# The last two feature groups of an MLP, run as one joint up and down tail

**Profiler page.** The page is one execution under the profiler, slowest core; times in us unless marked ns, Lnnn a source line. Parts: engine busy times, 40 slices in busy tenths (PEclk is TensorE's granted clock), DMA queues, the critical chain, the costliest instruction groups (busy, mean ns, idle before and its releaser), DMA issues.

```text
span 1530.2 us, 18290 instructions; the slowest of 8 cores (1516.2 to 1530.2 us)
## 1 busy us (share of the span) xinstructions
PE 1200.5 (78%) x5696; PEld 502.6 (33%) x5696; DVE 748.1 (49%) x1162; ACT 685.5 (45%) x1133; POOL 169.7 (11%) x109
## 2 busy tenths in 40 slices
PE   2699993777787766569648899649999999999960
PEld 1344431222222211113223444224444444444420
DVE  7600484322223244443861134864565565466685
ACT  1334321777777777771781162782102201201343
POOL 1100000000000000000450000450000000000158
PEclk9999996989898976769878989989999999999986
DMA  9423122000000000004413470103113132131023
GB/s 139 76 35 56 28 28 59 1 1 1 1 1 1 1 1 1 1 1 146 109 32 58 60 107 1 28 17 66 28 30 54 28 49 35 28 56 28 14 83 124
DMA packets 41917, 61.66 MB, mean 40 GB/s; under 512 B 2144, under 2 KB 28000, under 8 KB 41824
## 3 DMA queue, kind: packets, MB, share of 16 engines
q0 software_dynamic: 31760, 38.28, 16.6%
q1 hardware_dynamic: 10064, 22.23, 4.4%
HBM read 90.39 MB, written 8.39 MB: 65 GB/s over the span
## 4 chain that ended last, share of the span: by engine, by line
PE 62%; DVE 12%; ACT 11%; issue 8%; DMA 4%; POOL 1%; DVEq 0%; ACTq 0%; POOLq 0%; SPq 0%
PE psall L277 50%; PE psall L274 11%; ACT arena L284 7%; DVE arena L296 6%; ACT arena L290 2%; ACT arena L286 2%; DVE arena L797 2%; DVE arena L798 2%; DVE arena L305 1%; DMA arena<-w_in 1%; POOL arena L821 1%; DMA arena<-w_mv 1%; DMA arena<-x 1%; DVE psall L296 1%; DMA arena<-mem 1%
## 5 line engine op out<-in xcount | busy, mean ns | idle before, releaser
L277 PE MATMUL psall<-arena 128*128 128x512 bf16 (+5 forms) x4432 | 964.4, 384 | 64.1 <-DVE arena L296 30.6
L277 PEld LDWEIGHTS psall<-arena 128*128 128x128 bf16 (+1 forms) x4432 | 406.2, 99 | 634.7 <-issue 214.1
L284 ACT ACTIVATE arena<-psall 128x512 f32<-128x512 f32 (+7 forms) x512 | 343.0, 689 | 409.9 <-PE psall L277 363.8
L274 PE MATMUL psall<-arena 128*128 128x512 bf16 (+3 forms) x864 | 229.0, 386 | 136.3 <-ACT arena L284 83.2
L296 DVE TENSOR_TENSOR arena<-arena 128x512 bf16<-128x512 f32 (+2 forms) x266 | 210.2, 795 | 179.3 <-ACT arena L284 159.7
L296 DVE TENSOR_TENSOR arena<-arena,psall 128x512 f32<-128x512 f32 x224 | 153.4, 687 | 33.4 <-PE psall L277 28.6
L290 ACT CAST arena<-psall 128x512 bf16<-128x512 f32 (+1 forms) x118 | 68.2, 578 | 205.9 <-PE psall L277 205.7
L274 PEld LDWEIGHTS psall<-arena 128*128 128x128 bf16 x864 | 68.6, 102 | 245.3 <-issue 214.1
L296 DVE TENSOR_TENSOR arena<-psall,arena 128x512 f32<-128x512 f32 (+2 forms) x128 | 85.2, 687 | 95.8 <-ACT arena L284 48.8
L821 POOL TENSOR_TENSOR arena<-arena 128x1024 f32<-128x1024 f32 x48 | 114.3, 2383 | 145.9 <-DVE arena L296 144.7
L286 ACT ACTIVATE arena<-arena 128x1 f32<-128x1 f32 x96 | 73.6, 767 | 107.0 <-DVE arena L300 102.5
(11 more groups left out here) (26 smaller groups left out, 204.2 us busy)
## 6 DMA issues: line engine op xcount, KB each, us to landing
arena<-x SPq DMA_DIRECT2D x32, 256.0 KB, 3.0
arena<-w_up POOLq DMA_DIRECT2D x8, 1024.0 KB, 8.6
arena<-w_down POOLq DMA_DIRECT2D x8, 1024.0 KB, 8.3
out<-arena SPq DMA_DIRECT2D x16, 512.0 KB, 2.6
arena<-w_in POOLq DMA_DIRECT2D x6, 1024.0 KB, 12.9
arena<-x POOLq DMA_DIRECT2D x16, 256.0 KB, 3.7
arena<-lnp SPq DMA_DIRECT2D x3, 1024.0 KB, 6.5
arena<-w_o POOLq DMA_DIRECT2D x2, 1024.0 KB, 10.6
```

Of the source, the lines that this page charges most:

```text
L274: S.op("pe", lambda e: e.matmul(out, lhsT, rhs, start=start, stop=stop, skip_group_check=True), reads=reads, writes=writes)
L277: S.op("pe", lambda e: e.matmul(out, lhsT, rhs, start=start, stop=stop), reads=reads, writes=writes)
L284: S.op("act", lambda e: e.activation(out, in_, func, scale=scale), reads=reads, writes=writes)
```

**Starting point.**

| what | value |
|---|---|
| time, median of 3 | 1533.39 us (1532.7 to 1534.83) |
| profiled execution: time | 1531.71 us |
| profiled execution: span of its slowest core | 1530.2 us |
| TensorE busy (matmul) | 1200.5 us, 78% |
| VectorE busy | 748.1 us, 49% |
| ScalarE busy | 685.5 us, 45% |
| GpSimd busy | 169.7 us, 11% |
| chain that ended last, by engine | PE 62%, DVE 12%, ACT 11%, issue 8%, DMA 4% |

**Task.**

```python
def sq_relu_mlp(x, w_up, w_down):            # w_up 1024 x 4096, w_down 4096 x 1024
    return jnp.square(jax.nn.relu(x @ w_up)) @ w_down
...
y = sq_relu_mlp(x, w_up[l], w_down[l])
x = layer_norm(alpha * x + y, ln3_g[l], ln3_b[l])
```

**Patch.** Feature groups 0 to 5 run as before, all of up and then all of down. Groups 6 and 7 are run together: both are computed up for token group g + 1, then `mlp_down2` takes the four tiles of token group g, accumulates the 8 matmuls of both feature groups in one PSUM bank, adds it to `X` once, and pushes the tile into the layer norm pipeline. The four weight pieces of the two groups must be in memory at once, so the last piece (down weights of group 7) goes to a fourth buffer of the ring.

```diff
--- before.py
+++ after.py
@@ -360,7 +360,7 @@
 
         def issue_piece(k):
             kind, w_d, off = pieces[k]
-            wv_, rw_ = ring[k % 3]
+            wv_, rw_ = ring[3 if k == len(pieces) - 1 else k % 3]
             if kind == "c":
                 v = wv_.rearrange("p (k n) -> p k n", k=8)
                 src = w_d[:, off:off + 512].rearrange("(k p) n -> p k n", p=128)
@@ -1031,24 +1031,43 @@
                 if fg == 7:
                     pipe3.push(t)
 
+            x3_, rx3_ = A.bf16(4096, 1, "ring3")
+            ring.append((x3_, rx3_[0]))
+
+            def mlp_down2(wds, HTs, t):
+                for half in range(2):
+                    b = next_bank()
+                    n = 0
+                    for (wd, rwd), (HT, r_ht) in zip(wds, HTs):
+                        for fc in range(4):
+                            mm(PS[b][:], HT[:, fc, t * 128:(t + 1) * 128], wd[:, fc, half * 512:(half + 1) * 512],
+                               n == 0, n == 7, reads=[rwd, r_ht[t]], writes=[RPS[b]])
+                            n += 1
+                    dst = X[:, t, half * 512:(half + 1) * 512]
+                    tt(dst, dst, PS[b][:], ALU.add, [], [RPS[b], r_x[t]])
+                pipe3.push(t)
+
             rcs = {"i": 0}
-            for fg in range(8):
+            for fg in range(6):
                 HT, r_ht = hts[fg % 2]
                 wv_, rw_ = load_cols(w_up_d, fg * 512)
-                if fg < 7:
-                    for g in range(NG):
-                        mlp_up(fg, wv_, rw_, HT, r_ht, g)
-                    wd, rwd = load_rows(w_dn_d, fg * 512)
-                    for t in range(NT):
-                        mlp_down(fg, wd, rwd, HT, r_ht, t)
-                else:
-                    wd, rwd = load_rows(w_dn_d, fg * 512)
-                    mlp_up(fg, wv_, rw_, HT, r_ht, 0)
-                    for g in range(NG):
-                        if g + 1 < NG:
-                            mlp_up(fg, wv_, rw_, HT, r_ht, g + 1)
-                        for t in range(4 * g, 4 * g + 4):
-                            mlp_down(fg, wd, rwd, HT, r_ht, t)
+                for g in range(NG):
+                    mlp_up(fg, wv_, rw_, HT, r_ht, g)
+                wd, rwd = load_rows(w_dn_d, fg * 512)
+                for t in range(NT):
+                    mlp_down(fg, wd, rwd, HT, r_ht, t)
+            wu6 = load_cols(w_up_d, 6 * 512)
+            wd6 = load_rows(w_dn_d, 6 * 512)
+            wu7 = load_cols(w_up_d, 7 * 512)
+            wd7 = load_rows(w_dn_d, 7 * 512)
+            mlp_up(6, wu6[0], wu6[1], hts[0][0], hts[0][1], 0)
+            mlp_up(7, wu7[0], wu7[1], hts[1][0], hts[1][1], 0)
+            for g in range(NG):
+                if g + 1 < NG:
+                    mlp_up(6, wu6[0], wu6[1], hts[0][0], hts[0][1], g + 1)
+                    mlp_up(7, wu7[0], wu7[1], hts[1][0], hts[1][1], g + 1)
+                for t in range(4 * g, 4 * g + 4):
+                    mlp_down2((wd6, wd7), (hts[0], hts[1]), t)
             pipe3.flush()
 
         if stop_after < 6:
```

**Estimate beforehand.** TensorE bounds the joint part up to tile 8 (statistics at 1456.1 us), then VectorE for 30.2 us to tile 15, 27.2 us earlier: 1533.4 - 27.2 = 1506.2, plus a microsecond for late squares, gives 1507 us, range 1501 to 1515.

**Outcome.** Faster: a run takes 1.6% less time than it did.

The changed kernel takes 1508.27 us (median of 9 runs), against 1531.63 us for the kernel before (median of 10, with those measured beside it). The ratio is 0.9843, 95% interval 0.9831 to 0.9855: 1.6% faster. The forecast was 1507 us in a range of 1501 to 1515 us.

A forecast was written before the change was run, and what follows sets the result against it.

The forecast's parts named there:

- wait for weights: At the start of up group 7, TensorE was allowed 3 us of wait for weights landing at 1374.9 but wanted at 1372.8.
- TensorE as the limit in group 6, VectorE behind it: Up to group 6 TensorE sets the pace; in the last group it is busy 43.53 of 55.00 us and VectorE ends last.
- The sum: Joint tail: TensorE's 384 matmuls (82.9 us) lead to tile 8, VectorE's 30.2 us to tile 15, which comes 27.2 us earlier.
- two gains: Groups 6 and 7: 32 additions of 0.69 us gone, and layer norms begun while TensorE still has work; neither priced separately.
- The microsecond for late squares: Between two groups of tiles: 1 us added for VectorE being late with the eight squares.
- The way to a slower time: Squares queue behind layer norms, TensorE stands some 10 us in each of three rounds, weights 9 us late: about 1540 us; slower 0.03.

**Why the prediction was right.**

**The main cause.** In the kernel before, TensorE worked through the down matmuls of group 6 (128 of 0.216 us, 27.6 us) before VectorE began the last layer norms, and later, beside the layer norms, it stood waiting for VectorE. The change runs these matmuls beside the layer norms, where TensorE had time to spare, and because they go into the same PSUM bank as group 7's, they bring VectorE no addition there. In the chain of work that ended last TensorE used to hand over to VectorE 67 us after the first relu of group 6, with all sixteen token tiles still to be finished; now it does so after 91 us on the slowest core, with eight left. Measured from that relu to the last tile's first statistics, the last tile comes 27.4 us earlier on six of the eight cores. The single sum is what makes it pay: with an addition for each feature group put back and everything else of the change kept, 20.3 of the 27.4 us were lost (some 19 us at the very end), and the kernel took 1522.5 and 1527.2 us instead of 1504.7. With the single sum kept and the interleaving of up and down taken out, it took 1505.1 us, the same as the change.

The same distance in us, on cores with the short wait for weights or none:

| | an addition for each group | one addition for both |
|---|---|---|
| less interleaved | 145.9 (the kernel before: group 7 alone interleaved) | 121.1 (all of up, then all of down) |
| up and down of both groups interleaved | 138.8 | 118.5; without the wait for weights 115.9 |

Only the second row changes the additions alone: 20.3 us. Read down, the finer interleaving is worth 7.1 and 2.6 us, or 5.2 without the wait. The first row changes the order as well, since with all of up first the layer norms start 57.8 us after that relu, against 70.3 in the kernel before.

**TensorE as the limit in group 6, VectorE behind it: right.** The forecast read from the stretches that TensorE was busy for all of its time in group 6 and for 43.53 of 55.00 us later, with VectorE ending last. After the change TensorE has no wait for VectorE at all, where it had 14.2 us.

**The sum: right, but its two gains were not told apart.** The forecast placed TensorE's arrival at tile 8 (384 matmuls of 0.216 us after the start), then let VectorE run its measured 30.2 us to tile 15, and got 27.2 us less. Measured were 27.4 us on the six cores and 23.6 on the slowest, and 30.5 us from tile 8 to tile 15. It placed tile 8 at 88.5 us after the first relu of group 6; it came at 87.9 us on a core with the short wait and at 91.8 on the slowest. But it named two gains, 32 additions fewer and layer norms that start while TensorE still works, without a price for either. The experiments give it: the layer norms' earlier start with the additions in place brings 7.1 us, and taking the additions out brings another 20.3. The split holds in this order only: with the single sum in place already, the interleaving adds no more than 2.6 us.

Nor do the additions count for their length, 32 x 0.69 = 22 us of VectorE, but for their place. In the kernel before, group 6's 32 additions stood in its down stage, where TensorE sets the pace, and cost nothing. The joint tail by itself would move them into the stretch where VectorE sets the pace. There they cost 1.7 us a tile: TensorE waits for VectorE again (10.9 to 14.3 us, by core), and tile 8 to tile 15 takes 42.6 us instead of 30.5. With one addition for both groups the tail gets group 6's matmuls and no addition of group 6.

**The wait for weights: right in kind, too small on the cores that count.** The forecast gave it 3 us. The transfer is issued when the last matmul on its buffer is done, at the start of group 6, and is wanted after 32 matmuls, 6.9 us. On six cores it landed 8.5 to 8.9 us after its issue, and TensorE waited 2.3 to 2.7 us. On the other two, one of them the slowest, it took 10.7 and 11.0 us, and TensorE waited 4.5 and 4.7 us and then worked for some matmuls at the 1.2 GHz level (0.43 us apart instead of 0.216), which cost another 1.7 us: 6.2 us and more in place of 3. After waits of 2.2 to 2.8 us the granted clock stayed at 1.00. This is the term that was mis-sized. In the Trainium skill, "TensorE: Matmul & The Clock Gate", section "Wait — 56ns, not 53.3ns?", back-to-back matmuls of 512 columns start 426.7 ns apart at 1.2 GHz and 215.7 ns at 2.4 GHz. The trace agrees: 0.43 us after the wait, 0.216 in the stretch of group 6. With the up weights in the fourth buffer, issued 27 us earlier, there is no wait, the distance is 115.9 us on all cores, and the kernel took 1500.1 us.

**The microsecond for late squares: not seen.** It was added for VectorE being late with the squares between two rounds. TensorE shows no wait for VectorE, so whatever delay there was did not reach it; no run varied the banks or the relu buffers that may have taken it up.

**The total is nearer than its parts, by luck.** This microsecond and the wait that was set too low went opposite ways. And the forecast took its 26.4 us off 1533.4 us, the median of the first three runs; over ten runs the kernel before takes 1531.63, and the change saves 23.4 us. From 1531.63 the same forecast would have given 1505.2 us, 3.1 us under the measured time instead of 1.3.

**The way to a slower time: it did not come.** TensorE was to stand still some 10 us in each round while squares queue behind layer norms. With one addition it never stands still for VectorE. With an addition for each group it does, by 10.9 us in all on the slowest core and up to 14.3 on the others.

**What stays open.** Why the transfer takes some 2 us longer on two of eight cores was not found. In another profiled run of the changed kernel it took 8.4 to 9.1 us on all eight; with the additions put back it took 11.2 us on one core, which waited 5.0 us; with all of up first it took 10.2 to 12.4 us on four cores, where nothing waited for it.

**What to carry to other kernels.**

When two engines take turns as the limit, count each engine's work in the stretch where it is the limit, after the reordering and not before. Moving work into a tail is a gain only if the tail's limiting engine gets less of it, and here a sum kept in the accumulator did what the reordering alone did not. After a reordering, list the transfers again by when they can be issued and when they are wanted: an extra buffer belongs to the piece with the least time between the two, here 6.9 us against 27.6.

**What the hardware showed that was not expected.**

A wait of 4.5 to 4.7 us cost TensorE 1.7 us more at 1.2 GHz afterwards, and one of 2.3 to 2.7 us nothing, so 2.2 more microseconds of waiting cost 3.9.

VectorE's squares are stretched by GpSimd. The changed kernel's timeline at the start of a round, GpSimd and then VectorE:

```profile
1418.56 2.34 POOL L818 TENSOR_TENSOR arena<-arena 128x1024 f32<-128x1024 f32 x1
1421.04 2.62 POOL L821 TENSOR_TENSOR arena<-arena 128x1024 f32<-128x1024 f32 x1
...
1419.65 1.80 DVE L296 TENSOR_TENSOR arena<-arena 128x512 bf16<-128x512 f32 x1
1421.62 2.58 DVE L296 TENSOR_TENSOR arena<-arena 128x512 bf16<-128x512 f32 x1 [0.17 <-DVE arena L296]
```

A square that takes 0.69 us alone took 1.80 and 2.58, and each ended about 0.54 us after the GpSimd instruction that was running when it began (1420.90 and 1421.45; 1423.66 and 1424.20). Additions that read a PSUM bank stayed at 0.69 us beside GpSimd. The Trainium skill, "SBUF — State Buffer", section "SBUF: two separate sides", says that VectorE with two SBUF inputs and GpSimd take a shared pair of ports by an exclusive lock, for the whole instruction. The trace agrees: the square waits for the other's end and doesn't share with it. It costs about 1.1 + 1.9 = 3.0 us of VectorE here, and no run took it away to see whether the time would follow. In the kernel before such squares stand in the chain that ended last (2.60 us at 1477.49); in the changed kernel they all come before tile 8, where that chain is TensorE's.
